# A second shifted copy of the long convolution's input made on the chip, by VectorE

## The chip, the cores and the metric

The kernel runs on the 8 cores of one Trainium2 chip. Each core computes one of the eight sequences of the batch, with all weights, and no core talks to another. The metric is the time on the device, in microseconds, of the slowest core. A core has five engines with a queue of instructions each: TensorE (PE in the profile, matmuls), VectorE (DVE), ScalarE (ACT), GpSimd (POOL) and SyncE (SP, which only issues DMAs here). They are kept in step by semaphores: a finished instruction counts one up, and another engine's queue waits for a value.

## What is computed

One decoder block. The input, with 16 learned meta tokens in front, is RMS-normalised and projected once (1024 to 2560). The projection feeds two mixers of 512 channels, whose outputs are concatenated and projected back; a SwiGLU feed-forward part of width 2816 follows. The change lies in the second mixer:

```
xn  = rms_norm(h, pre_mix_norm)
b_gate, c_gate, h_a, glu_val, glu_gate = split(xn @ w_in)
y_a = b_gate * causal_depthwise_conv(c_gate * h_a, conv_a_w)       # 3 taps
g   = glu_val * sigmoid(glu_gate)
z   = causal_depthwise_conv(g, conv_b_w) + conv_b_bias             # 31 taps
y_b = silu(layer_norm(z))
h   = h + rms_norm(concat(y_a, y_b) @ w_out)
h   = h + rms_norm(swiglu(rms_norm(h)))
```

## The kernel before, in words

Activations lie with channels on the 128 partitions and tokens along the free dimension. The 512 channels of the long convolution are four chunks `cc` of 128, the 2048 tokens four blocks `tg` of 512. A pair is a unit `m = 4*tg + cc`, 16 in all. The first phase of the kernel goes through the units in that order.

For unit m, TensorE computes the value and the gate (`glu_v`, `glu_g`, 16 matmuls of 512 columns through the helper `proj`, L400). ScalarE takes the sigmoid (L673), and VectorE writes the product g in bf16 to `gt[m % 4]` (L868), behind the last 30 elements of the block before, the halo. The convolution of the unit runs on TensorE three units later (`conv`, L465, `AHEAD = 3`): 32 matmuls, each of which treats 32 channels with four taps at once. For that, the partitions of `g4[m % 4]` hold four copies of g: group `s4` of 32 partitions holds the 32 channels shifted by `s4` tokens, for each of four quarters `q` of the chunk. Three copies come by DMA: SP writes g to `gd` in HBM (`write_g`, L347) and, after the product of the next unit is written, reads it back three times (`read_g`, L358). The fourth, `s4 = 3`, is made by GpSimd in four copies of 32x540 (`copy_g`, L278). GpSimd then copies the halo within `gt` (L283), for which VectorE's product four units later waits. TensorE's `conv` waits for all reads and copies. ScalarE takes the result out of PSUM (L683, L690), and VectorE adds sums for the layer norm (`ln_add`, L888 and L892).

Beside the units, in the same queues, the next block's input is prepared. ScalarE computes statistics of x (L650 to L659), VectorE normalises each tile of 128 tokens (`x_norm`, L841), TensorE transposes it (`x_tr`, L407), and VectorE copies the transposed tile to `xnT` (`x_copy`, L851). TensorE starts block `tg` only when all four tiles of it are in `xnT`. The units at which this is done are written out in `X_AT = {1: 1, 2: 4, 3: 8}`: for block t VectorE norms two tiles ahead of the product of unit `X_AT[t]+1` and two behind it, copies two tiles behind the product of the unit after that, and the other two behind the product of unit `X_AT[t]+3` (for t = 1, all four in unit 3). The x tiles are thus handled by VectorE in units 2 and 3, 5 to 7, and 9 to 11.

Later phases do the short convolution with the rest of the layer norm (119 to 218 us in the profiled execution), the output projection, and the feed-forward part. There, TensorE's work stands ready most of the time.

Of the kernel before, what the change touches and what calls it, by code (L numbers as in the profile page):

```python
# [28 lines left out]
NRG = 4  # L29
AHEAD = 3  # L30
NM = 8
G4W = 512 + 4 * (NM - 1)
# [3 lines left out]
def build_nc():  # L36
# [31 lines left out]
    def sem(name):  # L68
        return root.enter_context(nc.semaphore(name))
# [82 lines left out]

    s_ident, s_ones, s_zero = sem("s_ident"), sem("s_ones"), sem("s_zero")
    s_mask, s_w4, s_row = sem("s_mask"), sem("s_w4"), sem("s_row")
    s_gc, s_gh = sem("s_gc"), sem("s_gh")

    s_xtr, s_gbc = sem("s_xtr"), sem("s_gbc")
    s_bv, s_bg, s_bz = sem("s_bv"), sem("s_bg"), sem("s_bz")
# [63 lines left out]
    def pool_prog(pool):  # L222
# [41 lines left out]
        def copy_g(m):  # L264
            pool.wait_ge(s_glu, m + 1)
            if m == 0:
                pool.wait_ge(s_w4, 4)
            else:
                pool.wait_ge(s_gh, min(m, 12))
            if m < 4:  # L270
                pool.wait_ge(s_glum, m + 1)
                pool.wait_ge(s_zero, NRG)
            else:
                pool.wait_ge(s_bz, m - 3)
            for q in range(4):
                if 4 * m + q > 0:
                    pool.wait_ge(s_gc, 4 * m + q)
                pool.tensor_copy(g4[m % NRG][96:128, q, :],  # L278
                                 gt[m % NRG][32 * q:32 * q + 32, 18:18 + G4W]).then_inc(s_gc, 1)
            if m < 12:  # L280
                pool.wait_ge(d_gw[m % NRG], 16 * (m // 4 + 1))
                pool.wait_ge(s_gc, 4 * m + 4)
                pool.tensor_copy(gt[m % NRG][:, 15:GOFF], gt[m % NRG][:, 527:527 + 31]).then_inc(s_gh, 1)  # L283

        for m in range(8):
# [37 lines left out]
    def sp_prog(sp):  # L323
        def load_x(i):
            if i >= NXS:
                sp.wait_ge(s_xn, i - NXS + 2)
            sp.dma_start(out=ystage[:, i % NXS, :], in_=x_d[i * 128:(i + 1) * 128, :]).then_inc(d_x[i % NXS], 16)

        sp.dma_start(out=grow, in_=gains_d[0:1, :]).then_inc(d_ga, 16)
        sp.dma_start(out=meta_sb, in_=meta_d).then_inc(d_meta, 16)  # L330
        for i in range(4):
            load_x(i)
        sp.dma_start(out=cw[:, :], in_=cw_d).then_inc(d_cw, 16)
        sp.dma_start(out=parT[:, :, :].rearrange("p c k -> p (c k)"), in_=par_d).then_inc(d_par, 16)
        sp.wait_ge(d_x[1], 16)
        for i in range(4, 8):
            load_x(i)


        def write_g(m):  # L340
            cc, tg = m % 4, m // 4
            sp.wait_ge(s_glu, m + 1)
            if tg == 0:
                sp.wait_ge(s_glum, cc + 1)
                sp.wait_ge(s_zero, NRG)
            c0 = 0 if tg == 0 else GOFF
            sp.dma_start(out=gd[cc, :, c0 + 512 * tg:GOFF + 512 * (tg + 1)],  # L347
                         in_=gt[m % NRG][:, c0:GOFF + 512]).then_inc(d_gw[m % NRG], 16)


        def read_g(m):
            cc, tg = m % 4, m // 4
            sp.wait_ge(d_gw[m % NRG], 16 * (m // NRG + 1))
            if m >= NRG:
                sp.wait_ge(s_bz, m - NRG + 1)
            for s4 in range(3):
                u0 = 15 + tg * 512 + s4
                sp.dma_start(out=g4[m % NRG][32 * s4:32 * s4 + 32, :, :],  # L358
                             in_=gd[cc, :, u0:u0 + G4W].rearrange("(q c) u -> c q u", q=4)).then_inc(d_g4[m % NRG], 16)

        for m in range(NU):
            write_g(m)
            if m >= 1:
                read_g(m - 1)

            if m < 8:
                load_x(8 + m)
        read_g(NU - 1)
        sp.wait_ge(s_xn, NT + 1)
        sp.dma_start(out=gain_a[:, :], in_=gains_d[2:3, :].partition_broadcast(128)).then_inc(d_ga, 16)  # L370
        sp.dma_start(out=gain_b[:, :], in_=gains_d[1:2, :].partition_broadcast(128)).then_inc(d_gb, 16)
        sp.wait_ge(s_post, 2 * NT)
        sp.dma_start(out=gain_b[:, :], in_=gains_d[3:4, :].partition_broadcast(128)).then_inc(d_gb, 16)

        def xn2_tr(i):
            sp.wait_ge(s_fn, i + 1)
            sp.dma_start_transpose(out=xn2T[:, :, (i - 8) * 128:(i - 7) * 128], in_=xn[i % 2][:, :]).then_inc(
                d_tr[i % 2], 16)

        sp.wait_ge(s_bu, 2 * NF)  # L380
        xn2_tr(8)
        xn2_tr(9)
        for i in range(NT):
            if 10 + i < NT:
                xn2_tr(10 + i)
            if i < NT - 1:
                sp.wait_ge(s_res, 2 * i + 2)
                sp.dma_start(out=out_d[i * 128:(i + 1) * 128, :], in_=h[:, i, :]).then_inc(d_out, 16)
            else:
                for dh in range(2):  # L390
                    sp.wait_ge(s_res, 2 * i + dh + 1)
                    sp.dma_start(out=out_d[i * 128:(i + 1) * 128, dh * 512:(dh + 1) * 512],
                                 in_=h[:, i, dh * 512:(dh + 1) * 512]).then_inc(d_out, 16)
        sp.wait_ge(d_out, 16 * (NT + 1))


    def pe_prog(pe):
# [55 lines left out]
        def conv(m):  # L453
            cc = m % 4
            pe.wait_ge(s_w4, cc + 1)
            pe.wait_ge(d_g4[m % NRG], 48 * (m // NRG + 1))
            pe.wait_ge(s_gc, 4 * m + 4)
            if m >= 2:
                pe.wait_ge(s_zb, m - 1)
                pe.wait_ge(s_sq, m - 1)  # L460
            else:
                pe.wait_ge(s_glum, 3 + m)
            for k in range(NM):
                for q in range(4):
                    mm = pe.matmul(banks[6 + m % 2][32 * q:32 * q + 32, :], w4[:, 4 * cc + q, k, :],  # L465
                                   g4[m % NRG][:, q, 4 * k:4 * k + 512], start=(k == 0), stop=(k == NM - 1))
            mm.then_inc(s_bz, 1)
# [350 lines left out]
    def dve_prog(dve):  # L818
# [43 lines left out]
        def glu(m):  # L862
            dve.wait_ge(s_sig, m + 1)
            dve.wait_ge(s_bv, m + 1)
            if m >= NRG:
# [2 lines left out]
            dve.tensor_tensor(out=gt[m % NRG][:, GOFF:GOFF + 512], in0=banks[m % 2][:, :], in1=tmpA[m % 2][:, :],  # L868
                              op=ALU.mult).then_inc(s_glu, 1)

        def glu_meta(cc):
            dve.wait_ge(s_sigm, cc + 1)
            dve.wait_ge(s_bvm, cc + 1)
            dve.tensor_tensor(out=gt[cc][:, 30:GOFF], in0=bank_meta(cc, 0), in1=sig_meta[:, cc, :],
                              op=ALU.mult).then_inc(s_glum, 1)
# [19 lines left out]
        for m in range(NU):  # L895
# [7 lines left out]
            for t in range(1, NG):  # L903
                if m == X_AT[t] + 1:
                    x_norm(4 * t + 3)
                    x_norm(4 * t + 4)
                if m == X_AT[t] + 2:
                    x_copy(4 * t + 1)
                    x_copy(4 * t + 2)
                if m == (X_AT[t] + 2 if t == 1 else X_AT[t] + 3):  # L910
                    x_copy(4 * t + 3)
                    x_copy(4 * t + 4)
            if m >= AHEAD:
                ln_add(m - AHEAD)

# [196 lines left out]
```

## Time and profile before

| what | us |
|---|---|
| timed runs: median (lowest to highest of 3) | 739.82 (736.58 to 740.58) |
| the profiled execution: its time | 736.3 |
| its span, slowest core (6) | 734.8 |
| spans of the 8 cores | 729.8 to 734.8 |
| TensorE busy | 708.1 (96%) |
| VectorE busy | 293.4 (40%) |
| ScalarE busy | 235.2 (32%) |
| GpSimd busy | 151.1 (21%) |

The profile is of one execution, on the slowest core. A span reaches from a core's first to its last instruction; the execution's own time has 1.5 us more around it. A busy share is a mean over phases with different limits: in a stretch where VectorE is busy all the time, its 40% over the span say nothing. In the timelines an instruction's duration counts to the end of its last write, and the next one can start some 0.08 us earlier than that, so durations in a row overlap a little. "Idle before" is time in which the engine waited, and behind the arrow stands what ended the wait.

### The profile page before, as it was taken

Reading aid. Unit: us, or ns where it says so; the run is one execution under the profiler, and the core shown is the slowest. Engines: PE = TensorE matmul, PEld = TensorE weight load, DVE = VectorE, ACT = ScalarE, POOL = GpSimd, SP = SyncE. Lnnn points to the kernel's source line nnn. Section 1 sums busy time; section 2 is a strip of 40 time slices with the busy share of each in tenths; the row PEclk is TensorE's granted clock in tenths of the full one; section 3 lists DMA queues with packets and bytes.
Section 4 is the critical chain, followed back from the end, with each engine's and each line's share of the span. In section 5 each row is a group of like instructions: output and inputs, shape, how many; then the busy total and the mean of one; then the engine's idle time right before and its main releaser. Section 6 shows DMA issues by size and latency. Waiting matters only on the chain.

```text
span 734.8 us, 11367 instructions; the slowest of 8 cores (729.8 to 734.8 us)
## 1 busy us (share of the span) xinstructions
PE 708.1 (96%) x3860; PEld 324.8 (44%) x3860; DVE 293.4 (40%) x487; ACT 235.2 (32%) x483; POOL 151.1 (21%) x247
## 2 busy tenths in 40 slices
PE   3989999999999999999999999999999999999996
PEld 2434444444444544444444444444444444444442
DVE  4257553489886872211211254432221221113332
ACT  5545633565446652111111143212111111112111
POOL 3666573001003322222221100000111111000000
PEclk9999999999999999999999999999999999999999
DMA  8965776145226999777764542213544544301111
GB/s 199 201 174 150 167 145 152 36 88 102 44 43 118 203 155 209 121 113 115 116 102 71 86 103 80 80 58 83 86 71 73 86 71 74 58 1 58 58 58 58
DMA packets 44826, 74.68 MB, mean 102 GB/s; under 512 B 12625, under 2 KB 20945, under 8 KB 44770
## 3 DMA queue, kind: packets, MB, share of 16 engines
q0 software_dynamic: 21600, 44.57, 37.3%
q1 hardware_dynamic: 23170, 29.38, 13.9%
q8 instruction: 32, 0.52, 0.3%
q14 instruction: 24, 0.20, 0.1%
HBM read 97.48 MB, written 10.53 MB: 147 GB/s over the span
## 4 chain that ended last, share of the span: by engine, by line
PE 88%; DVE 3%; issue 3%; ACT 2%; DMA 2%; SPq 0%; DVEq 0%; ACTq 0%
PE bank L400 58%; PE bank L622 21%; PE bank L578 6%; PE bank L465 2%; DMA sb_y<-x 1%; PE bank L407 1%; DVE sb_xnT L851 1%; ACT sb_zb L650 1%; DMA sb_g4mem<-gd 1%; DVE sb_zb L841 1%; DVE sb_gt L868 0%; ACT L656 0%; DVE sb_sq L951 0%; ACT sb_tmpA L673 0%; DVE sb_h L1025 0%
## 5 line engine op out<-in xcount | busy, mean ns | idle before, releaser
L400 PE MATMUL bank<-sb_xn2T,sb_wr 128*128 128x512 bf16 x1408 | 304.2, 379 | 0.0
L400 PEld LDWEIGHTS bank<-sb_xn2T,sb_wr 128*128 128x128 bf16 x1408 | 137.6, 98 | 166.3
L1054 DVE TENSOR_TENSOR sb_actb<-bank,sb_sring 128x512 bf16<-128x512 f32 x88 | 60.8, 691 | 238.2 <-PE bank L400 236.8
L622 PE MATMUL bank<-sb_w_down,sb_actb 128*128 128x512 bf16 x704 | 152.3, 379 | 0.0
L808 ACT ACTIVATE sb_sring<-bank 128x512 f32<-128x512 f32 x88 | 52.5, 597 | 243.2 <-PE bank L400 243.1
L622 PEld LDWEIGHTS bank<-sb_w_down,sb_actb 128*128 128x128 bf16 x704 | 68.8, 98 | 83.2
L400 PE MATMUL bank<-sb_xnT,sb_wr 128*128 128x512 bf16 (+1 forms) x448 | 85.9, 350 | 0.0
L227 POOL DMA_DIRECT2D sb_wr<-w_gate x44 | 23.2, 528 | 273.3 <-PE bank L400 273.3
L400 PE MATMUL bank<-sb_xnT,sb_w_out 128*128 128x512 bf16 x256 | 62.6, 398 | 3.2 <-DVE sb_xnT L851 3.2
L400 PEld LDWEIGHTS bank<-sb_xnT,sb_wr 128*128 128x128 bf16 x448 | 38.6, 97 | 46.5 <-issue 3.1
L278 POOL COPY sb_g4mem<-sb_gt 32x540 bf16<-32x540 bf16 x64 | 52.6, 822 | 29.2 <-PE bank L465 10.7
L578 PE MATMUL bank<-sb_w_out,sb_y 128*128 128x512 bf16 x256 | 56.9, 379 | 1.4 <-DVE sb_h L1025 1.4
L779 ACT ACTIVATE sb_sq_junk<-bank 128x512 bf16<-128x512 f32 x32 | 19.1, 596 | 108.4 <-PE bank L622 108.4
L400 PEld LDWEIGHTS bank<-sb_xnT,sb_w_out 128*128 128x128 bf16 x256 | 24.4, 101 | 36.3 <-issue 12.7
L578 PEld LDWEIGHTS bank<-sb_w_out,sb_y 128*128 128x128 bf16 x256 | 24.6, 98 | 29.9 <-issue 1.8
L227 POOL DMA_DIRECT2D sb_wr<-w_up x44 | 23.2, 528 | 65.9 <-PE bank L400 64.2
L997 DVE TENSOR_TENSOR sb_t_tok<-bank,sb_gain_b 128x512 f32<-128x512 f32 x32 | 22.0, 687 | 28.7 <-ACT sb_sq_junk L779 28.7
L465 PE MATMUL bank<-sb_g4mem,sb_w 128*32 128x512 bf16 x512 | 30.6, 380 | 1.5 <-DMA sb_g4mem<-gd 1.5
L1004 DVE TENSOR_TENSOR sb_stats<-sb_stats 128x1 f32<-128x1 f32 x16 | 2.5, 158 | 60.9 <-ACT sb_sq_junk L779 60.9
L1013 DVE SCALAR_TENSOR_TENSOR sb_h<-sb_t_tok,sb_stats,sb_h 128x512 f32<-128x512 f32 x32 | 22.6, 748 | 3.1 <-DVE sb_stats L1008 3.1
L308 POOL DMA_DIRECT2D sb_h<-x x16 | 13.9, 870 | 45.9 <-DVE sb_h L1025 45.9
L1025 DVE SCALAR_TENSOR_TENSOR sb_h<-bank,sb_stats,sb_gain_b 128x512 f32<-128x512 f32 x32 | 22.5, 746 | 1.7
(95 smaller groups left out, 458.8 us busy)
## 6 DMA issues: line engine op xcount, KB each, us to landing
sb_wr<-w_gate POOLq DMA_DIRECT2D x44, 256.0 KB, 3.5
sb_wr<-w_up POOLq DMA_DIRECT2D x44, 256.0 KB, 4.5
sb_y<-x SPq DMA_DIRECT2D x16, 512.0 KB, 6.9
sb_h<-x POOLq DMA_DIRECT2D x16, 512.0 KB, 7.9
out<-sb_h SPq DMA_DIRECT2D x15, 512.0 KB, 2.6
sb_g4mem<-gd SPq DMA_DIRECT2D x48, 135.0 KB, 3.9
sb_w_down<-w_down POOLq DMA_DIRECT2D x22, 256.0 KB, 6.6
sb_wr<-w_in POOLq DMA_DIRECT2D x12, 256.0 KB, 4.6
```

The lines of the kernel that those rows point to most:

```text
L227: pool.dma_start(out=wring[n % NWR][:, :, :].rearrange("p k e -> p (k e)"), in_=chunks[n][0]).then_inc(d_w[n % NWR], 16)
L278: pool.tensor_copy(g4[m % NRG][96:128, q, :], gt[m % NRG][32 * q:32 * q + 32, 18:18 + G4W]).then_inc(s_gc, 1)
L400: mm = pe.matmul(bank[:, 0:ncol], w[:, k, :], src[:, k, col0:col0 + ncol], start=(k == 0), stop=(k == KD - 1))
L465: mm = pe.matmul(banks[6 + m % 2][32 * q:32 * q + 32, :], w4[:, 4 * cc + q, k, :], g4[m % NRG][:, q, 4 * k:4 * k + 512], start=(k == 0), s ...
L578: mm = pe.matmul(banks[2 * (i % 3) + dh][:, :], y[:, k, i * 128:(i + 1) * 128], w_out[:, k, dh * 512:(dh + 1) * 512], start=(k == 0), stop ...
L622: mm = pe.matmul(banks[bank_d(g) + dh][:, :], actb[:, f, j * 128:(j + 1) * 128], w_down[:, f, dh * 512:(dh + 1) * 512], start=(f == 0), st ...
L779: act.activation(out=dst[:, dh * 512:(dh + 1) * 512], in_=banks[bank0 + dh][:, :], func=AF.Square, accum_out=scol(SH + 2 * i + dh)).then_i ...
L808: act.activation(out=sring[n % 2][:, :], in_=bank_a(n)[:, :], func=AF.Silu).then_inc(s_silu, 1)
L997: dve.tensor_tensor(out=t1_tok[:, cols], in0=banks[bank0 + dh][:, :], in1=gain_b[:, cols], op=ALU.mult).then_inc(s_post, 1)
L1013: dve.scalar_tensor_tensor(out=h[:, i, cols], in0=t1_tok[:, cols], scalar=scol(G_RS + i), in1=h[:, i, cols], op0=ALU.mult, op1=ALU.add).th ...
L1025: dve.scalar_tensor_tensor(out=dst[:, dh * 512:(dh + 1) * 512], in0=banks[bank0 + dh][:, :], scalar=scol(RS + i), in1=gain_b[:, dh * 512:( ...
L1054: dve.tensor_tensor(out=actb[:, f, t2 * 512:(t2 + 1) * 512], in0=bank_u(n)[:, :], in1=sring[n % 2][:, :], op=ALU.mult).then_inc(s_act, 1)
```

## The change

GpSimd keeps its copy (`s4 = 3`). The copy with `s4 = 2` is now made by VectorE: a new `copy_g(m)` stands in its queue behind the product of unit m and behind what is done there for the x tiles, and ahead of `ln_add(m - 3)`. It waits for VectorE's own product, and from unit 4 on for the convolution of unit m - 4, which read the same buffer; then it issues four copies of 32x540 bf16, from partitions 32q to 32q+31 of `gt` to partitions 64 to 95 of `g4`. SP reads only two copies from `gd`. TensorE's `conv` waits for the two reads, VectorE's four copies and GpSimd's four; GpSimd's halo copy waits for VectorE's copies too.

```diff
--- before.py
+++ after.py
@@ -152,7 +152,7 @@
 
     s_ident, s_ones, s_zero = sem("s_ident"), sem("s_ones"), sem("s_zero")
     s_mask, s_w4, s_row = sem("s_mask"), sem("s_w4"), sem("s_row")
-    s_gc, s_gh = sem("s_gc"), sem("s_gh")
+    s_gc, s_gh, s_gv = sem("s_gc"), sem("s_gh"), sem("s_gv")
 
     s_xtr, s_gbc = sem("s_xtr"), sem("s_gbc")
     s_bv, s_bg, s_bz = sem("s_bv"), sem("s_bg"), sem("s_bz")
@@ -280,6 +280,7 @@
             if m < 12:
                 pool.wait_ge(d_gw[m % NRG], 16 * (m // 4 + 1))
                 pool.wait_ge(s_gc, 4 * m + 4)
+                pool.wait_ge(s_gv, 4 * m + 4)
                 pool.tensor_copy(gt[m % NRG][:, 15:GOFF], gt[m % NRG][:, 527:527 + 31]).then_inc(s_gh, 1)
 
         for m in range(8):
@@ -353,7 +354,7 @@
             sp.wait_ge(d_gw[m % NRG], 16 * (m // NRG + 1))
             if m >= NRG:
                 sp.wait_ge(s_bz, m - NRG + 1)
-            for s4 in range(3):
+            for s4 in range(2):
                 u0 = 15 + tg * 512 + s4
                 sp.dma_start(out=g4[m % NRG][32 * s4:32 * s4 + 32, :, :],
                              in_=gd[cc, :, u0:u0 + G4W].rearrange("(q c) u -> c q u", q=4)).then_inc(d_g4[m % NRG], 16)
@@ -453,7 +454,8 @@
         def conv(m):
             cc = m % 4
             pe.wait_ge(s_w4, cc + 1)
-            pe.wait_ge(d_g4[m % NRG], 48 * (m // NRG + 1))
+            pe.wait_ge(d_g4[m % NRG], 32 * (m // NRG + 1))
+            pe.wait_ge(s_gv, 4 * m + 4)
             pe.wait_ge(s_gc, 4 * m + 4)
             if m >= 2:
                 pe.wait_ge(s_zb, m - 1)
@@ -868,6 +870,18 @@
             dve.tensor_tensor(out=gt[m % NRG][:, GOFF:GOFF + 512], in0=banks[m % 2][:, :], in1=tmpA[m % 2][:, :],
                               op=ALU.mult).then_inc(s_glu, 1)
 
+
+        def copy_g(m):
+            dve.wait_ge(s_glu, m + 1)
+            if m < 4:
+                dve.wait_ge(s_glum, m + 1)
+                dve.wait_ge(s_zero, NRG)
+            else:
+                dve.wait_ge(s_bz, m - 3)
+            for q in range(4):
+                dve.tensor_copy(g4[m % NRG][64:96, q, :],
+                                gt[m % NRG][32 * q:32 * q + 32, 17:17 + G4W]).then_inc(s_gv, 1)
+
         def glu_meta(cc):
             dve.wait_ge(s_sigm, cc + 1)
             dve.wait_ge(s_bvm, cc + 1)
@@ -910,6 +924,7 @@
                 if m == (X_AT[t] + 2 if t == 1 else X_AT[t] + 3):
                     x_copy(4 * t + 3)
                     x_copy(4 * t + 4)
+            copy_g(m)
             if m >= AHEAD:
                 ln_add(m - AHEAD)
```

## Rows read from the trace of the kernel before

**Rows 1.** The page's first part: busy us (share of the span) and instructions by engine.

```profile
PE 708.1 (96%) x3860; PEld 324.8 (44%) x3860; DVE 293.4 (40%) x487; ACT 235.2 (32%) x483; POOL 151.1 (21%) x247
```

**Rows 2.** TensorE's waits, whole span: total us, times, longest.

```profile
PE bank L400 <- DVE sb_xnT L851: 3.2, 3, 1.1
...
PE bank L465 <- DMA sb_g4mem<-gd: 1.5, 2, 1.2
```

**Rows 3.** TensorE's timeline: start us, us, line, tiles, count, [idle before <-releaser].

```profile
44.26 1.21 PE L407 MATMUL bank<-sb_ident_b,sb_zb 128*128 128x128 bf16 x16 [1.77 <-DVE sb_xnT L851]
46.52 5.30 PE L400 MATMUL bank<-sb_xnT,sb_w_out 128*128 128x512 bf16 x16 [1.05 <-DVE sb_xnT L851]
...
68.75 1.08 PE L407 MATMUL bank<-sb_ident_b,sb_zb 128*128 128x128 bf16 x16
...
72.76 3.61 PE L400 MATMUL bank<-sb_xnT,sb_w_out 128*128 128x512 bf16 x16 [1.05 <-DVE sb_xnT L851]
...
97.50 3.61 PE L400 MATMUL bank<-sb_xnT,sb_w_out 128*128 128x512 bf16 x16 [1.05 <-DVE sb_xnT L851]
...
126.28 1.91 PE L465 MATMUL bank<-sb_g4mem,sb_w 128*32 128x512 bf16 x32 [1.17 <-DMA sb_g4mem<-gd]
```

**Rows 4.** VectorE's timeline, first group of x tiles (36 to 46 us).

```profile
39.95 2.88 DVE L841 SCALAR_TENSOR_TENSOR sb_zb<-sb_y,sb_stats,sb_gain_a 128x1024 bf16<-128x1024 f32 x2
```

**Rows 5.** VectorE's timeline, second group of x tiles.

```profile
62.35 2.85 DVE L841 SCALAR_TENSOR_TENSOR sb_zb<-sb_y,sb_stats,sb_gain_a 128x1024 bf16<-128x1024 f32 x2
65.13 1.11 DVE L888 TENSOR_TENSOR sb_zs<-sb_zs,sb_zb 128x512 f32<-128x512 f32 x1
66.16 1.11 DVE L892 TENSOR_TENSOR sb_zz<-sb_zz,sb_sq 128x512 f32<-128x512 f32 x1
67.20 0.68 DVE L868 TENSOR_TENSOR sb_gt<-bank,sb_tmpA 128x512 bf16<-128x512 f32 x1
67.80 1.27 DVE L851 COPY sb_xnT<-bank 128x1024 bf16<-128x1024 bf16 x2
...
69.59 1.11 DVE L892 TENSOR_TENSOR sb_zzr<-sb_zz,sb_sq 128x512 fp32r<-128x512 f32 x1
...
71.23 1.27 DVE L851 COPY sb_xnT<-bank 128x1024 bf16<-128x1024 bf16 x2
```

**Rows 6.** By stretch: us; PE, PEld, DVE, ACT, POOL busy; granted clock, DMA share, GB/s.

```profile
59.40:72.80 13.40, 12.35 (x128) 6.42 (x127) 13.10 (x15) 6.28 (x10) 8.50 (x11) 1.00 0.51 124
84.00:97.50 13.50, 12.45 (x128) 6.32 (x127) 13.15 (x15) 6.39 (x10) 8.72 (x10) 1.00 0.54 112
...
47.00:48.00 1.00, 1.00 (x4) 0.31 (x3) 0.00 (x0) 0.00 (x0) 0.84 (x2) 0.50 0.91 247
```

**Rows 7.** VectorE: two rows of its timeline, two by form (busy, mean ns, idle).

```profile
148.44 0.16 DVE L936 COPY sb_xn<-sb_xn 128x2 bf16<-128x2 bf16 x1
148.50 0.68 DVE L982 TENSOR_TENSOR sb_y<-bank,sb_tmpB 128x512 bf16<-128x512 f32 x1
...
L868 DVE TENSOR_TENSOR sb_gt<-bank,sb_tmpA 128x512 bf16<-128x512 f32 x16 | 11.0, 685 | 24.0 <-ACT sb_tmpA L673 19.1 <-POOL sb_gt L283 4.9
...
L848 DVE COPY sb_xnT<-bank 128x128 bf16<-128x128 bf16 x1 | 0.2, 226 | 0.6 <-PE bank L407 0.6
```

**Rows 8.** VectorE's add and GpSimd's copy: ns min/median/max; then GpSimd's timeline.

```profile
L888 DVE TENSOR_TENSOR sb_zs<-sb_zs,sb_zb x4: 679/1114/1114, 65.1 to 149.7; 128x512 f32<-128x512 f32 x4
...
L278 POOL COPY sb_g4mem<-sb_gt x64: 627/635/1445, 29.3 to 121.7; 32x540 bf16<-32x540 bf16 x64
...
40.50 4.36 POOL L278 COPY sb_g4mem<-sb_gt 32x540 bf16<-32x540 bf16 x4 [0.31 <-POOL sb_gt L283]
...
45.51 2.92 POOL L278 COPY sb_g4mem<-sb_gt 32x540 bf16<-32x540 bf16 x4 [0.31 <-POOL sb_gt L283]
...
62.75 5.02 POOL L278 COPY sb_g4mem<-sb_gt 32x540 bf16<-32x540 bf16 x4 [4.87 <-DVE sb_gt L868]
```

**Rows 9.** The chain of waits near 120 us: start us, us, what.

```profile
120.49 5.34 DMA sb_g4mem<-gd
```

## The prediction

> **What bounds the kernel now.** I read four views, in this order. The busy shares say that TensorE works for 96% of the span [rows 1], so only two things move the end: work added to TensorE, or a stall of TensorE. TensorE's waits [rows 2] name the stalls: 3.2 us behind VectorE's x copies into `xnT` (L851), three times, and only 1.5 us behind the reads of the shifted copies, which are what the change makes fewer of. TensorE's own timeline [rows 3] places them. It sits idle before 44.26 and before 46.52 us (1.77 + 1.05), 1.05 us before 72.76 and 1.05 us before 97.50, each time for an x copy; the wait for a shifted copy is 1.17 us, before 126.28. From there on, phase after phase, TensorE is full, so a shift made here reaches the end.
>
> VectorE's timeline ahead of two of those stalls [rows 5] is without a gap: from 62.35 to 72.5 us each instruction starts as the one before it ends. By stretches [rows 6] VectorE is busy for 13.10 of the 13.40 us from 59.4 to 72.8, and 13.15 of the 13.50 from 84.0 to 97.5; TensorE leaves 1.05 us of each. In these stretches VectorE sets the time. The first group (36 to 46 us) is the same: two norms of 2.88 us, then the products, then four x copies for which TensorE waits [rows 3, 4].
>
> **What the change removes.** 16 of 48 reads from `gd`, one per unit. Fewer issues on SP and 32 of 48 landings to wait for. What it can return is the wait before 126.28: 1.17 us on this core, where one read flew 5.34 us [rows 9]. The chain passes through the second issue of that unit, which stays; I take 0.5 us back, bounds 0 and 1.2. The other 0.3 us that TensorE waited for reads [rows 2] I count at nothing.
>
> **What it adds.** Sixty-four copies of 32x540 bf16 on VectorE, four after each unit's product. What they cost depends on where they fall. Units 0, 1, 3, 4, 7, 8 and 11 to 15 end in idle time of VectorE, or run where TensorE takes each product two units later; I cost them at nothing. Their cover is VectorE's idle time before L868, 24.0 us in all [rows 7]. On the path lie five sets: unit 2 (between the norms and the x copies that TensorE awaits at 44.26), units 5 and 6 (after the norms ending near 65.1, and after the x copies begun at 67.80), and units 9 and 10, the same pattern 24.7 us later. Twenty copies.
>
> **Duration of one.** No row has this copy. A two-element copy on VectorE occupies the engine 0.06 us (148.44 to 148.50, though it reads 0.16: starts come about 0.08 earlier than ends) [rows 7]. A bf16 copy of 1024 elements from PSUM takes 0.60 start to start (two in 1.27), one of 128 reads 226 ns [rows 5, 7]; that slope, 0.51 ns per element, gives 540 elements 0.35. One element per 1.04 ns, about what the f32 add of 512 has (0.68 alone, less its ends) [rows 8], would be 0.63. So the ends are 0.06 and 0.63, the nearest row says 0.35. Since this copy reads SBUF and not PSUM, and has one source, I take 0.21, the middle between 0.06 and 0.35.
>
> The Trainium skill speaks to this twice. "VectorE: DVE Perf Modes", section "Mode 2×_1P", wants operands on 4 bytes for packed pairs; the source here starts at element 17, an odd one, so by it the copy would move two elements per cycle, an estimate of 0.35 us. "Vector Engine (DVE) Microarchitecture Reference", section "Performance modes — why throughput varies by op and dtype", holds that alignment changes nothing and that a copy within SBUF moves four, an estimate of 0.21. No row here decides; the twenty copies would differ by 2.8 us, 750.3 by the one and 747.5 by the other.
>
> **What it costs beside GpSimd.** The rows show a second price. L888, an add with both inputs in SBUF, takes 679 ns at its fastest and 1114 ns at the median [rows 8]; the long ones lie where GpSimd runs its shifted copies, as at 65.13 and 66.16, under GpSimd's four from 62.75 to 67.77 [rows 5, 8]. Products and x copies, which read PSUM, stay at 0.68. GpSimd's copy takes 627 ns alone and up to 1445. So the two engines take turns, and a turn of GpSimd costs VectorE some 0.43 us. Whether a one-source copy takes part is shown by no row; bounds: nothing, and 0.43 for each of the twenty. That VectorE and GpSimd share one pair of ports, held for a whole instruction, and that fast copies use it, is in the Trainium skill, "SBUF — State Buffer", section "Who interferes with whom"; the row on L888 agrees for adds.
>
> I take it that the copies take part. Four of GpSimd's copies alone take 2.92 us [rows 8], so they start some 0.76 us apart, and they hold the turn for 0.43, so two VectorE copies of 0.21 fit between turns: four copies take 0.84 and two turns, 1.7 us. Unit 2: +1.7 (its copies start near 42.8, when the two norms end [rows 4]; GpSimd is amid its own four, from 40.50 to 44.86 [rows 8], and what VectorE did next, products and x copies, paid no turn). Unit 5: 0.84 of copies; three turns where before there were two (those L888 and L892 paid), +1.3. Unit 6: 0.84, three or four turns where L892 paid one, +1.4. Units 5 and 6 together +2.7; units 9 and 10 likewise +2.7. TensorE takes nearly all of it: x copy and transpose alternate, with 0.3 us of slack before 68.75, after which TensorE catches up only into a longer wait at 72.76. Sum 1.7 + 2.7 + 2.7 = 7.1 us.
>
> Waits: VectorE's new waits (its own product, unit m-4's convolution) are met when it reaches them, as TensorE issues that convolution before the gate that the product needed. GpSimd's halo copy waits for VectorE; queued behind it are the next unit's copies and, from unit 8, weight loads. It may come 2 us later; the product that needs it is four units (over 20 us) off.
>
> **Clock.** After the first group's stalls the granted clock fell to 0.50 (47 to 48 us), and sixteen matmuls that take 3.61 us at 72.76 took 5.30 [rows 3, 6]: 1.7 us at 1.2 instead of 2.4 GHz. Before 72.76 and 97.50 TensorE now stands idle 1.05 us and the clock stays; with 2.7 more each is like the first group's 2.8. I count one fall of the two, 1.7 us; bounds 0 and 3.4.
>
> **Sum.** 7.1 + 1.7 − 0.5 = +8.3 us. On the profiled execution's own time, 736.3 (span 734.8 and 1.5 around it), 744.6. The median of the timed runs is 739.8, 3.5 above the profiled one, with runs from 736.6 to 740.6; the same step on it gives 748.1. As the profiled one lies near the lowest, I say 747.5.
>
> **Rivals.** (a) Slow copies: 0.63 each, one port, no turns. Unit 2 +2.5; units 5 and 6 +5.0, less the three turns that L888 and L892 no longer pay (1.3), +3.8; again +3.8; both clock falls +3.4; −0.5: +13, or 752. For it: the odd start. Against: VectorE's PSUM copies already run at twice that rate. Chance 0.15. (b) Cheap copies: 0.21 each, no turns, no fall: 4.2 − 0.5 = +3.7, or 743.5. For it: no row shows a one-source operation taking turns. Chance 0.2. (c) Covered copies: VectorE is not what TensorE waits for, since x copies wait on the transposes or ScalarE's statistics, and the copies slip into that slack (under 0.5 us). Speaks for it: most of VectorE's idle time before L868 ends with ScalarE [rows 7]. Against: the gapless ten microseconds after. +0 to +1.7, or 740.5. Chance 0.08. (d) Faster: the read relief decides. If the landings carry the end of the first phase on the slowest core, with only two landings the 1.2 us before 126.28 goes, and the copies hide as in (c): 738.5, more only if the clock no longer falls at 47 us (1.7), 736.8. It decides as soon as the five sets together cost TensorE under 1.2 us, that is under 0.06 per copy, the two-element copy's. Chance 0.03. (e) The change doesn't do what it says, as copies that cross partition quarters could run as several passes, far above 0.63: 760 and more, 0.02. The forecast keeps 0.52.
>
> **How the numbers follow.** What a measurement here can tell from no change is about 0.5%, 3.7 us. Slower by more: the forecast, (a), (e), nearly all of the forecast's range, and half of (b): 0.78. Same: the rest of (b), (c) and a part of the forecast's and (d)'s: 0.19. Faster: 0.03. The range: 742 takes in most of (b), 753 takes in (a).
>
> **What would show it.** In the changed profile: the 32x540 copy's duration on VectorE (a row of 0.28 to 0.3 with its tail, stretched to 0.6 to 0.7 beside GpSimd); VectorE busy for 16 us ahead of the second and third long wait, and those waits 2.5 to 3 us instead of 1.05; the stall before 44.26 longer by 1.7; granted clock 0.50 after one of them; GpSimd's copies longer than before in the mean. Wrong if the waits for L851 stay near 3.2 us in total, if TensorE's path passes through GpSimd's halo copy, or if a copy takes 0.63 or more.

## The result, and the profile after

The changed kernel takes 751.0 us (median of 4 timed runs, 749.8 to 753.0) against 739.1 before: a ratio of 1.0185, 95% interval 1.0164 to 1.0206, or +11.9 us between the medians. The two figures differ, since 11.9 us are 1.6%: only four runs of the kernel before (736.6 to 740.6) stand behind its median, and in a series of the experiments below, where its median is 737.6, a kernel that does the same on the path loses 13.2 us. In some executions half of the chip shows a lower granted clock and the time is up to 19% longer; these are left out of every ratio, and out of the medians given for the experiments. The forecast was 747.5, within 742 to 753. The profiled execution took 751.06 us, with spans of 745.7 to 749.5 on the cores; its slowest core is core 1, which had been core 6 before.

The first rows are from the page of the changed kernel: busy us by engine, and two groups (busy, mean ns, idle before). Line numbers have moved by up to 15: L853 is the x copy, L870 the product, L902 and L906 the sums, L882 the new copy.

```profile
PE 712.7 (95%) x3860; PEld 326.6 (44%) x3860; DVE 325.9 (43%) x551; ACT 235.8 (31%) x483; POOL 146.6 (20%) x247
...
L278 POOL COPY sb_g4mem<-sb_gt 32x540 bf16<-32x540 bf16 x64 | 45.4, 709 | 40.3 <-DVE sb_gt L870 23.2
L882 DVE COPY sb_g4mem<-sb_gt 32x540 bf16<-32x540 bf16 x64 | 35.7, 558 | 3.3 <-DVE sb_gt L870 0.8
```

TensorE is busy 4.6 us longer with the same 3860 matmuls [rows 1], a first sign that it ran at the lower clock for longer; VectorE has 32.5 us more. A new copy takes 558 ns in the mean. GpSimd's copies, of which I had expected longer ones, became shorter: 709 ns where they took 822.

TensorE's waits (total us, times, longest) and the starts of its timeline that answer to [rows 2, 3]:

```profile
PE bank L408 <- DVE sb_xnT L853: 7.8, 3, 4.8
PE bank L401 <- DVE sb_xnT L853: 7.5, 3, 3.2
```

```profile
47.92 1.86 PE L408 MATMUL bank<-sb_ident_b,sb_zb 128*128 128x128 bf16 x16 [4.79 <-DVE sb_xnT L853]
50.84 5.43 PE L401 MATMUL bank<-sb_xnT,sb_w_out 128*128 128x512 bf16 x16 [1.05 <-DVE sb_xnT L853]
...
74.85 1.21 PE L408 MATMUL bank<-sb_ident_b,sb_zb 128*128 128x128 bf16 x16 [1.49 <-DVE sb_xnT L853]
...
81.22 5.30 PE L401 MATMUL bank<-sb_xnT,sb_w_out 128*128 128x512 bf16 x16 [3.20 <-DVE sb_xnT L853]
...
111.47 5.30 PE L401 MATMUL bank<-sb_xnT,sb_w_out 128*128 128x512 bf16 x16 [3.20 <-DVE sb_xnT L853]
```

The reader is to see three things. The stall ahead of the first transposes is 4.79 us where it was 1.77. The stalls ahead of the two later blocks are 3.20 where they were 1.05, each with another 1.49 ahead of its transposes. And the sixteen matmuls behind each of the three stalls take 5.3 to 5.4 us on this core: the clock fell behind all three, where before it fell behind the first alone [rows 3, 6], and there on five of the eight cores. Now all eight have a mean granted clock of 0.989 or 0.990, but not all in the same way. Cores 0, 1, 3 and 5 pay at all three stalls. Cores 2, 4, 6 and 7 pay at one of the two later ones, and behind the first the clock stays low for longer, so that the block there takes 5.7 to 6.6 us. Core 4 in the changed kernel:

```profile
48.10 6.36 PE L401 MATMUL bank<-sb_xnT,sb_w_out 128*128 128x512 bf16 x16 [1.05 <-DVE sb_xnT L853]
...
79.40 3.61 PE L401 MATMUL bank<-sb_xnT,sb_w_out 128*128 128x512 bf16 x16 [3.17 <-DVE sb_xnT L853]
```

VectorE's timeline of the second group, which answers to [rows 5]:

```profile
66.81 2.85 DVE L843 SCALAR_TENSOR_TENSOR sb_zb<-sb_y,sb_stats,sb_gain_a 128x1024 bf16<-128x1024 f32 x2
69.69 2.48 DVE L882 COPY sb_g4mem<-sb_gt 32x540 bf16<-32x540 bf16 x4
72.20 0.69 DVE L902 TENSOR_TENSOR sb_zs<-sb_zs,sb_zb 128x512 f32<-128x512 f32 x1
72.81 0.70 DVE L906 TENSOR_TENSOR sb_zz<-sb_zz,sb_sq 128x512 f32<-128x512 f32 x1
73.43 0.68 DVE L870 TENSOR_TENSOR sb_gt<-bank,sb_tmpA 128x512 bf16<-128x512 f32 x1
74.03 1.27 DVE L853 COPY sb_xnT<-bank 128x1024 bf16<-128x1024 bf16 x2
75.33 2.50 DVE L882 COPY sb_g4mem<-sb_gt 32x540 bf16<-32x540 bf16 x4
77.86 0.69 DVE L902 TENSOR_TENSOR sb_zsr<-sb_zs,sb_zb 128x512 fp32r<-128x512 f32 x1
78.47 0.69 DVE L906 TENSOR_TENSOR sb_zzr<-sb_zz,sb_sq 128x512 fp32r<-128x512 f32 x1
79.09 0.68 DVE L870 TENSOR_TENSOR sb_gt<-bank,sb_tmpA 128x512 bf16<-128x512 f32 x1
79.69 1.27 DVE L853 COPY sb_xnT<-bank 128x1024 bf16<-128x1024 bf16 x2
```

It is still without a gap. From the norms to the first x copies it takes 7.22 us (66.81 to 74.03), before 5.45 (62.35 to 67.80); from there to the last two 5.66, before 3.43. So +1.77 and +2.23: 4.0 us per group. A set of four copies takes 2.5 us, and the adds between sets are back at 0.69 us from 1.11, since GpSimd is through with its copies by then.

In the first group VectorE's path is its products and one set. Before (behind the norms of [rows 4]) and after:

```profile
43.44 1.27 DVE L851 COPY sb_xnT<-bank 128x1024 bf16<-128x1024 bf16 x2
```

```profile
41.02 2.84 DVE L843 SCALAR_TENSOR_TENSOR sb_zb<-sb_y,sb_stats,sb_gain_a 128x1024 bf16<-128x1024 f32 x2
43.90 2.48 DVE L882 COPY sb_g4mem<-sb_gt 32x540 bf16<-32x540 bf16 x4
...
47.09 1.28 DVE L853 COPY sb_xnT<-bank 128x1024 bf16<-128x1024 bf16 x2
```

From the norms to the x copies it takes 6.07 us, before 3.49: 2.6 us more.

Why 2.5 us shows when single copies are looked at. VectorE and GpSimd in the copies of unit 6 (start us, us):

```profile
75.18 0.63 POOL L278 COPY sb_g4mem<-sb_gt 32x540 bf16<-32x540 bf16 x1
75.33 0.64 DVE L882 COPY sb_g4mem<-sb_gt 32x540 bf16<-32x540 bf16 x1
75.94 0.63 POOL L278 COPY sb_g4mem<-sb_gt 32x540 bf16<-32x540 bf16 x1
76.00 0.73 DVE L882 COPY sb_g4mem<-sb_gt 32x540 bf16<-32x540 bf16 x1
76.71 0.64 POOL L278 COPY sb_g4mem<-sb_gt 32x540 bf16<-32x540 bf16 x1
76.76 1.06 DVE L882 COPY sb_g4mem<-sb_gt 32x540 bf16<-32x540 bf16 x2
```

```profile
50.62 0.29 DVE L882 COPY sb_g4mem<-sb_gt 32x540 bf16<-32x540 bf16 x1
L882 DVE COPY sb_g4mem<-sb_gt x64: 294/627/736, 30.2 to 137.0; 32x540 bf16<-32x540 bf16 x64
L278 POOL COPY sb_g4mem<-sb_gt x64: 627/632/1446, 30.3 to 137.7; 32x540 bf16<-32x540 bf16 x64
```

The two engines alternate, one copy each, at GpSimd's pace: GpSimd starts at 75.18, 75.94, 76.71, as it does alone, and VectorE at 75.33, 76.00 and 76.76, its first three copies stretched to over 0.6 us. The last row holds the third copy and the fourth, 1.06 us together; the fourth, behind the end of GpSimd's last, takes 0.30. Alone (50.62) a VectorE copy takes 0.29. GpSimd keeps its 0.63; VectorE pays for the sharing.

Where the time came in, by stages. From the timelines of all eight cores, before and after, I took the start of the sixteen matmuls of units 4, 8 and 12 and of the first layer-norm sum behind the last unit; the medians over the cores:

| TensorE reaches | before, us | after, us | stage longer by |
|---|---|---|---|
| unit 4 | 45.33 | 48.84 | 3.5 |
| unit 8 | 71.15 | 79.68 | 5.0 |
| unit 12 | 96.26 | 109.44 | 4.7 |
| first layer-norm sum | 138.03 | 152.01 | 0.8 |

All of it, 14.0 us on the median core of these two executions, comes in ahead of 152 us, and nearly all in the three groups of x tiles. The cores also part VectorE's share from the clock's. From unit 8 to unit 12 the stage grew by 4.0 us on cores 2 and 4, whose clock stayed up behind the stall ahead of unit 8, and by 5.6 or 5.7 on cores 3, 5 and 7, where it fell: 4.0 for VectorE's path, 1.7 for the clock. On the other three, where it fell too, it grew by 4.4 to 5.5.

### The profile page after: what moved, and what is told of

Read it like the earlier page. It is cut to its first block, busy times and chain, and to the rows that moved or that the text cites. A ratio compares the mean times of both kernels' runs of the same rounds, so it can differ in the third digit from the quotient of the medians.

```text
span 749.5 us, 11479 instructions; the slowest of 8 cores (745.7 to 749.5 us)
## 1 busy us (share of the span) xinstructions
PE 712.7 (95%) x3860; PEld 326.6 (44%) x3860; DVE 325.9 (43%) x551; ACT 235.8 (31%) x483; POOL 146.6 (20%) x247
## 4 chain that ended last, share of the span: by engine, by line
PE 86%; DVE 4%; issue 4%; ACT 3%; DMA 2%; DVEq 0%; SPq 0%; ACTq 0%
PE bank L401 56%; PE bank L624 20%; PE bank L580 6%; PE bank L467 2%; DMA sb_y<-x 2%; ACT sb_zb L652 1%; DVE sb_zb L843 1%; PE bank L408 1%; DVE sb_xnT L853 1%; DVE sb_gt L870 1%; ACT L658 1%; DVE sb_sq L966 0%; DVE sb_h L1040 0%; DVE sb_zsr L902 0%; DVE sb_zs L902 0%
## 5 line engine op out<-in xcount | busy, mean ns | idle before, releaser
L401 PE MATMUL bank<-sb_xnT,sb_w_out 128*128 128x512 bf16 x256 | 66.1, 414 | 7.5 <-DVE sb_xnT L853 7.5
L278 POOL COPY sb_g4mem<-sb_gt 32x540 bf16<-32x540 bf16 x64 | 45.4, 709 | 40.3 <-DVE sb_gt L870 23.2
L882 DVE COPY sb_g4mem<-sb_gt 32x540 bf16<-32x540 bf16 x64 | 35.7, 558 | 3.3 <-DVE sb_gt L870 0.8
```

What stands on the lines that cost most here:

```text
L278: pool.tensor_copy(g4[m % NRG][96:128, q, :], gt[m % NRG][32 * q:32 * q + 32, 18:18 + G4W]).then_inc(s_gc, 1)
L401: mm = pe.matmul(bank[:, 0:ncol], w[:, k, :], src[:, k, col0:col0 + ncol], start=(k == 0), stop=(k == KD - 1))
L882: dve.tensor_copy(g4[m % NRG][64:96, q, :], gt[m % NRG][32 * q:32 * q + 32, 17:17 + G4W]).then_inc(s_gv, 1)
```

## The experiments

All kernels were timed against the kernel before on the same chip; ratios are to that, and where I give a difference in us it is between medians of one series unless I say otherwise. The differences of code below are against the changed kernel. Several kernels share a form in which a set of units says who makes which copy.

**Which copies cost: off the path and on it.**

```diff
+DV = [0, 1, 3, 4, 7, 8, 11, 12, 13, 14, 15]     # first; second: [2, 5, 6, 9, 10]
-            for s4 in range(2):
+            for s4 in by_dma(m):
...
         def copy_g(m):
+            if m not in DV:
+                return
```

> VectorE makes the copy only for the eleven units that the prediction costed at nothing (0, 1, 3, 4, 7, 8, 11 to 15); units 2, 5, 6, 9, 10 get three copies by DMA, as before. Theory 'place' (a copy costs what it delays on VectorE between the norms and the x copies, nothing elsewhere): the time of the kernel before, 739 us, up to 1 less for the lighter reads near 126 us; granted clock falls once, as before. Rival 'everywhere' (the copies cost through GpSimd's halo copy, which waits for them, or through turns with GpSimd, in whatever unit): 11/16 of the 12 us, so about 747.

> The complement: VectorE makes the copy only for units 2, 5, 6, 9 and 10, the other eleven have three copies by DMA. 'Place': all of the loss, 751 us, clock 0.989 on every core. 'Everywhere': 5/16 of it, about 743.

Measured: the eleven units off the path 736.8 us, ratio 0.9989 (0.9978 to 1.0000), like the kernel before. The five on it 750.9 us, ratio 1.0176 (1.0161 to 1.0191), like the changed kernel. Forty-four copies cost nothing and twenty cost everything. "Everywhere" is out, and with it the wait of GpSimd's halo copy as a general cause. The first also bounds what the reads give back: with two reads for units 11 to 15, as in the changed kernel, it is at most 0.22% (1.6 us) below the kernel before, its ratio's middle 0.8 us.

**Turns or width.** GpSimd's copy goes by DMA, VectorE's copies stay.

```diff
-            for q in range(4):
+            for q in range(4 if m in PL else 0):     # PL = []
```

> VectorE makes its copy in all units, but GpSimd's copy goes by DMA, so three reads again and nobody to take turns with. Theory 'turns' (0.3 us of each copy is a turn of GpSimd, and before, L888 and L892 paid 0.43 each for three turns per group): copies at 0.32 us from start to start, 1.3 per set; +1.3 in the first group, +2.6 less 1.3 to 1.7 for the adds in each of the others, sum near +3.5, the clock falls fewer: 742 to 745 us. Rival 'width' (a copy takes 0.62 for its unaligned source or its change of partitions, whatever GpSimd does): copies stay at 0.62, 749 or more.

Measured: 744.1 us, ratio 1.0080 (1.0059 to 1.0100). The new copy over its 64 instances (ns min/median/max), and a set:

```profile
L906 DVE COPY sb_g4mem<-sb_gt x64: 293/295/299, 28.1 to 127.0; 32x540 bf16<-32x540 bf16 x64
...
65.65 1.27 DVE L906 COPY sb_g4mem<-sb_gt 32x540 bf16<-32x540 bf16 x4
```

Every copy takes 0.29 to 0.30 us, among them the one of the third quarter, which stays within its partitions; the copies start 0.33 apart and a set takes 1.27. "Width" is out: half of a set's 2.5 us is waiting for GpSimd. The loss is 6.4 us, where the five-unit kernel of the same series lost 13.2. I had expected 3.5 and a range to 745; the clock still fell behind all three stalls on four of the cores (0.989), behind two on three cores (0.994) and behind one on the last (0.996), which the sum had not in it. Its part of the 6.4 was not separated.

**The clock.** Spare matmuls keep TensorE busy while it waits; their results are overwritten unused.

```diff
+        def fill(m, n):
+            for k in range(n):
+                if k == 0:
+                    pe.wait_ge(s_glu, m - 1)
+                pe.matmul(banks[m % 2][:, :], wb[0][:, k % KD, :], xnT[:, k % KD, NMETA:NMETA + 512],
+                          start=True, stop=True)
...
+                if m > 0:
+                    fill(m, 4 if m == 4 else 12)
                 pe.wait_ge(s_xT, 4 * tg + 5)
...
+                    fill(m + 1, 5)
                     x_tr(4 * t + 3)
...
+                fill(4, 16)
                 x_tr(7)
```

> The changed kernel with spare matmuls (results overwritten unused) in TensorE's stalls: 16 ahead of the transposes near 48 us, 4 ahead of the block at 51, 5 and 12 ahead of the same places of the two later groups; all but the last of each lie in time that TensorE idled. Theory 'clock' (5.3 instead of 3.6 us for the sixteen matmuls behind each of three stalls is part of the loss): granted clock 1.00 through 45 to 120 us, three times 1.7 less, 746 us (up to 1 more where the spare matmuls overrun). Rival (the clock falls for something else than TensorE's idling, or the overrun eats it): 751, clock 0.989.

Measured: 744.8 us, ratio 1.0099 (1.0077 to 1.0122), 6.3 us less than the changed kernel had in its own series, and 6.1 less than the five-unit kernel in this one. The blocks behind the first and second stall and three us behind the second, with spare matmuls; then stretches behind the second and the first stall of the changed kernel. The last three columns of a stretch are granted clock, DMA share and GB/s:

```profile
48.43 3.61 PE L421 MATMUL bank<-sb_xnT,sb_w_out 128*128 128x512 bf16 x16 [0.18 <-DVE sb_xnT L886]
...
76.98 3.61 PE L421 MATMUL bank<-sb_xnT,sb_w_out 128*128 128x512 bf16 x16 [0.29 <-DVE sb_xnT L886]
77.00:80.00 3.00, 3.00 (x14) 1.35 (x15) 2.15 (x4) 0.65 (x2) 1.71 (x4) 1.00 0.77 119
```

```profile
81.00:84.00 3.00, 2.78 (x9) 1.08 (x10) 2.39 (x4) 0.67 (x2) 1.95 (x4) 0.64 0.84 239
...
51.00:54.00 3.00, 3.00 (x8) 1.03 (x7) 0.82 (x3) 0.00 (x0) 0.21 (x1) 0.50 0.25 97
```

The clock stays at 1.00 (2.4 GHz) where it was 0.64 and 0.50 in the mean, and sixteen matmuls take 3.61 instead of 5.30. Three times 1.7 is 5.1; transposes at 48 us, 1.86 us in the changed kernel and 1.21 here, add 0.6. That is 5.7 of the 6.1 to 6.3 us. The kernel before pays one such fall itself, so on the core shown, of the loss of the changed kernel the two added falls are 3.4 us and the slower transposes 0.6, a third of it.

**The odd start.** VectorE and GpSimd exchange their copies, so that VectorE's source starts at element 18.

```diff
-                dve.tensor_copy(g4[m % NRG][64:96, q, :],
-                                gt[m % NRG][32 * q:32 * q + 32, 17:17 + G4W]).then_inc(s_gv, 1)
+                dve.tensor_copy(g4[m % NRG][96:128, q, :],
+                                gt[m % NRG][32 * q:32 * q + 32, 18:18 + G4W]).then_inc(s_gv, 1)
```

> The changed kernel with the two on-chip copies swapped: VectorE makes the copy shifted by 3 (source from element 18, even), GpSimd the one shifted by 2 (source from element 17). Theory 'turns': a VectorE copy keeps 0.32 us alone and 0.62 beside GpSimd, the time stays at 751 us. Rival 'odd start' (the copy's 0.32 us, where 0.21 was forecast, is from its odd source element): copies at 0.21 alone and about 0.5 beside GpSimd, 20 of them 2.2 us less, 749 us or below.

Measured: 751.5 us, ratio 1.0165 (1.0142 to 1.0188). A set alone (start us, us):

```profile
50.00 1.27 DVE L906 COPY sb_g4mem<-sb_gt 32x540 bf16<-32x540 bf16 x4
```

1.27 us with an even start, 1.27 and 1.28 with an odd one. The start makes no difference, as the Trainium skill has it in "Vector Engine (DVE) Microarchitecture Reference", section "Performance modes — why throughput varies by op and dtype". The estimate of 0.21 us that the prediction drew from that section is not met: the copies start 0.33 apart. What else keeps them apart, when adds start before the one ahead has ended, wasn't tried.

**The same copies, in another place.** Unit 2's copies go behind the x copies of unit 3, those of 5 and 6 behind the x copies of unit 7, those of 9 and 10 behind those of 11.

```diff
-            copy_g(m)
+            for u in {2: (), 3: (2, 3), 5: (), 6: (), 7: (5, 6, 7), 9: (), 10: (), 11: (9, 10, 11)}.get(m, (m,)):
+                copy_g(u)
```

> The changed kernel with VectorE's copies of unit 2 moved behind the x copies of unit 3, of units 5 and 6 behind those of unit 7, and of 9 and 10 behind those of 11; all 64 copies stay. 'Place': no copy between the norms and the x copies, so 739 us less what L888 and L892 no longer pay in turns (GpSimd's next copies come later, as its halo copy waits): 736 to 739, clock as before. Rival (VectorE or GpSimd lack the time for the work at all, or the halo copies' wait reaches the products): a new wait of TensorE for VectorE's or GpSimd's copies or for the products, 742 or more.

Measured: 736.1 us, ratio 0.9958 (0.9941 to 0.9975), faster than the kernel before. VectorE's second group (compare [rows 5]) and TensorE behind it:

```profile
69.69 1.27 DVE L875 COPY sb_xnT<-bank 128x1024 bf16<-128x1024 bf16 x2
70.89 0.67 DVE L926 TENSOR_TENSOR sb_zsr<-sb_zs,sb_zb 128x512 fp32r<-128x512 f32 x1
71.49 0.68 DVE L930 TENSOR_TENSOR sb_zzr<-sb_zz,sb_sq 128x512 fp32r<-128x512 f32 x1
...
72.69 1.27 DVE L875 COPY sb_xnT<-bank 128x1024 bf16<-128x1024 bf16 x2
73.99 5.65 DVE L906 COPY sb_g4mem<-sb_gt 32x540 bf16<-32x540 bf16 x12
```

```profile
74.22 3.61 PE L421 MATMUL bank<-sb_xnT,sb_w_out 128*128 128x512 bf16 x16 [0.54 <-DVE sb_xnT L875]
...
98.38 3.61 PE L421 MATMUL bank<-sb_xnT,sb_w_out 128*128 128x512 bf16 x16 [0.45 <-DVE sb_xnT L875]
```

Twelve copies run in 5.65 us behind the x copies and nobody waits for them. The add L930 at 71.49, which paid a turn in the kernel before (1.11 at 69.59), takes 0.68: GpSimd's halo copy now waits for VectorE's deferred copies, and GpSimd's next copies with it, so they no longer stand beside the adds. TensorE's stalls are 0.54 and 0.45 instead of 1.05. The wait that I had put down as harmless here even helps. The shorter stalls give back 1.1 us of about 3 (0.42%); where the rest lies these profiles don't show.

**Four reads in the five units, nothing on the chip.**

```diff
+DV = [0, 1, 3, 4, 7, 8, 11, 12, 13, 14, 15]
+PL = [0, 1, 3, 4, 7, 8, 11, 12, 13, 14, 15]
```

> Units 2, 5, 6, 9 and 10 get all four copies by DMA, none on the chip; the other eleven have one by VectorE and one by GpSimd. 'Turns': VectorE's adds between the norms and x copies take 0.68 instead of 1.11 us, some 1.7 us less in the second and third group, of which TensorE can take back the 1.05 it idled in each: 735 to 736 us. Rival (TensorE's 1.05 us is the latency of the last transpose and copy, not VectorE's load): no gain, 737.5 as the kernel before.

Measured: 738.4 us against 739.6 in this series, ratio 0.9982 (0.9967 to 0.9997): less than expected. Of TensorE (the last row is of core 4), and of the stretch before its long wait:

```profile
97.23 3.61 PE L421 MATMUL bank<-sb_xnT,sb_w_out 128*128 128x512 bf16 x16 [0.47 <-DVE sb_xnT L875]
...
108.94 1.91 PE L489 MATMUL bank<-sb_g4mem,sb_w 128*32 128x512 bf16 x32 [2.38 <-DVE sb_g4mem L906]
...
108.67 1.91 PE L489 MATMUL bank<-sb_g4mem,sb_w 128*32 128x512 bf16 x32 [1.51 <-DMA sb_g4mem<-gd]
```

```profile
103.00:106.50 3.50, 3.50 (x19) 1.42 (x16) 3.00 (x6) 1.27 (x2) 2.98 (x5) 1.00 0.95 193
```

The mechanism held: adds at 0.68 and stalls of 0.47 in both groups. But before the convolution of unit 10 TensorE waited 2.38 us. The row names a copy of VectorE's, but unit 10 has none, and those of the units ahead of it had long been done; the release came from elsewhere. Four reads of unit 10 had been issued from 98.24 on, with the DMA engines busy for 0.95 of the time, and I take these to be it. Core 4 bears it out: there the same wait, 1.51 us, ends with a read that was in flight for 7.96 us. These two were the slowest cores of the profiled execution; the other six did not wait there. So part of the gain was paid with another resource. The clock also stayed low for longer behind the first stall (the block at 45.19 took 5.95 us), and what each of the two is worth wasn't parted.

**Spare matmuls in the kernel before.**

```diff
+DV = []                                          # three reads, as before
+                if m > 0:
+                    fill(m, 4)
...
+                fill(4, 8)
                 x_tr(7)
```

> The kernel before with spare matmuls (unused results) in TensorE's stalls: 8 ahead of the transposes near 44 us, 4 ahead of the 46.5, 72.8 and 97.5 us blocks each. 'Clock': no fall at 47 us on any core, 1.7 us less on those where it fell, of the slowest core's time 1 to 1.7 less: 736 us. Rival (slowest cores are slow for another reason, or the spare matmuls delay the path): 738 or more.

Measured: 737.1 us against 739.6, ratio 0.9970 (0.9953 to 0.9986). On the core shown the block at 47.86 takes 3.61 us. The kernel before, too, loses about 2 us to its clock (0.3%, with an interval from 0.1 to 0.5). Taken from the 6 us that spare matmuls gave the changed kernel, that leaves the clock some 4 us of the added loss, as above.

**Narrower turns.** GpSimd copies the same bytes as half as many f32 elements.

```diff
-                pool.tensor_copy(g4[m % NRG][96:128, q, :],
-                                 gt[m % NRG][32 * q:32 * q + 32, 18:18 + G4W]).then_inc(s_gc, 1)
+                pool.tensor_copy(g4[m % NRG][96:128, q, :].bitcast(F32),
+                                 gt[m % NRG][32 * q:32 * q + 32, 18:18 + G4W].bitcast(F32)).then_inc(s_gc, 1)
```

> The changed kernel with GpSimd's copies of the same bytes as 270 elements of f32 instead of 540 of bf16 (its source starts at an even element). Theory 'turns' (a VectorE copy beside GpSimd costs its own 0.32 us and the time that GpSimd's copy holds the turn, 0.43 of its 0.63): GpSimd's copy falls to 0.35 to 0.4, its turn to about 0.2, a set of four costs 1.7 to 2.1 us instead of 2.5; five sets make 2 to 4 less: 747 to 749. Rival (a turn costs the same whatever its width): 751, copies at 0.62.

Measured: 743.7 us (median of three runs) against 737.7, ratio 1.0095 (1.0064 to 1.0126), a greater gain than expected. GpSimd's and VectorE's copies (ns min/median/max), and two sets:

```profile
L296 POOL COPY sb_g4mem<-sb_gt x64: 403/408/1249, 28.3 to 129.0; 32x270 f32<-32x270 f32 x64
...
L906 DVE COPY sb_g4mem<-sb_gt x64: 293/396/511, 28.2 to 128.5; 32x540 bf16<-32x540 bf16 x64
...
66.78 1.80 DVE L906 COPY sb_g4mem<-sb_gt 32x540 bf16<-32x540 bf16 x4
...
71.75 1.59 DVE L906 COPY sb_g4mem<-sb_gt 32x540 bf16<-32x540 bf16 x4
```

GpSimd's copy fell from 632 to 408 ns, VectorE's beside it from 627 to 396 in the median, a set from 2.5 to 1.6 to 1.8 us. The price of a turn follows the width of GpSimd's copy. The step holds too: GpSimd's copies now start 0.54 us apart (67.15, 67.69), and VectorE's at 66.78, 67.21, 67.74 and 68.29, again one for each. Five sets, 0.7 to 0.9 us shorter each, are some 4 us. Shorter stalls (2.3 instead of 3.2 us) also kept the clock up on more of the blocks (0.991 to 0.994 on the cores), to which I put down the rest of the gain.

**Put together.** The copies behind the x tiles and narrow; then also with spare matmuls.

```diff
+            for u in {2: (), 3: (2, 3), 5: (), 6: (), 7: (5, 6, 7), 9: (), 10: (), 11: (9, 10, 11)}.get(m, (m,)):
+                copy_g(u)
+                pool.tensor_copy(g4[m % NRG][96:128, q, :].bitcast(F32), ...)
+                    fill(m, 4 if m == 4 else 2)      # second kernel only
...
+                fill(4, 8)                           # second kernel only
```

> VectorE's copies behind the x copies (as in e6) and GpSimd's copies as 270 f32. 'Turns': the adds between norms and x copies pay less than 1.11, TensorE's wait before the blocks of 72 and 97 us shrinks below 0.5: 735 to 736 us. Rival (nothing left to gain there, since the last transpose and copy take 0.45 us anyway): 736, as e6.

> As e10, with spare matmuls (unused results) in TensorE's stalls: 8 ahead of the transposes near 44 us, 4 ahead of the block at 46, 2 ahead of those of 72 and 97 us. 'Clock': no fall of the granted clock at 47 us, 1.7 us less than e10 on the cores where it fell: 734 us. Rival (the slowest core's time is set elsewhere, or the spare matmuls push the block back by as much): as e10.

Measured, against 737.7: 733.2 us, ratio 0.9947 (0.9927 to 0.9966), and 732.8 us, ratio 0.9939 (0.9921 to 0.9957). The two can't be told apart by these intervals, so spare matmuls on top are not shown to help, though in the timelines they do what was expected: the start of unit 12 is at 94.22 us in the median core without and 92.86 with them. Both kernels beat the one before by half a per cent.

## The prediction, point by point

**What bounds the kernel.** Right. VectorE set the time in the three groups of x tiles; moving the copies out of them removes the loss, and copies in the eleven other units cost nothing that these runs can show.

**What the change gives back.** I took 0.5 us. The row that it rested on (1.17 us before 126.28) is gone in the changed profile, but before, too, only three cores waited for a read in that part (0.5 to 1.2 us); the eleven-unit kernel bounds it between 0 and 1.6 us. Not refuted, not resolved.

**The duration of a copy: missed.** I took 0.21 us from start to start. The copy's own row, 0.29, came out as forecast, but copies start 0.33 apart: they don't overlap by 0.08 as the adds and the x copies do, on which I had modelled them. The nearest row, 0.35, would have been the better choice than the middle between it and the lower end.

**Turns with GpSimd: right in kind, missed in size.** One-source copies within SBUF do take turns here. I priced a set of four at 0.84 and two turns, 1.7 us; it takes 2.5. This is the term that failed, and it hangs on the one before: two copies of 0.21 begin within the 0.33 us that GpSimd leaves between its turns, two of 0.33 don't. So, as I read it, each VectorE copy waits for one of GpSimd's: 0.33 and a turn of 0.43 make 0.76, the period of GpSimd's copies, and VectorE falls into step with it. The step is in the rows; that it comes about by this arithmetic is my inference. With measured sizes the groups are 2.6, 4.0 and 4.0, against 1.7, 2.7 and 2.7. A slip added to it: by my own counts unit 6 was 0.84 and two or three turns more, 1.7 to 2.1, where I wrote 1.4, so that the three groups should have been forecast at 7.7 to 8.5 us and not 7.1.

The Trainium skill's rule in "SBUF — State Buffer", section "Who interferes with whom", says that the engine that issues second fully blocks until the first is done. For one VectorE copy the trace agrees: issued at 75.33 beside GpSimd's of 75.18 to 75.81, it takes 0.64 us and alone 0.29; that in a series it is VectorE that pays (2.5 instead of 1.3 us a set) and GpSimd hardly at all (2.92 us as when alone) is what this case's rows add.

**The clock: missed by one.** I counted one more fall, with an upper bound of two; on the core shown and on three others both later stalls cost it. That is 3.4 us instead of 1.7, and 0.6 more because the transposes ahead of unit 4 now run in the fall as well. On the other four cores one of the two later stalls cost it, and the fall behind the first stall lasted longer than on the first four.

**The sum.** 7.1 became 10.6, the clock 1.7 became 4.0, 0.5 was returned or somewhat more: +14 on the profiled execution, where 14.8 was measured (751.06 less 736.3), and +11.9 on the medians. The forecast of 8.3 was too small in two of its terms, and in the same direction, so that the time came out near the upper end of the range. That it lies inside is in part luck: I had drawn the range up to 753 to take in rival (a), whose mechanism is not the one found.

**Rivals.** (a), slow copies with one port, gave 752, nearer to the measured time than my forecast, for another reason: the copy did take 0.62 beside GpSimd, but as 0.33 and a wait. Without GpSimd it doesn't, which (a) would have had. The time alone could not tell the two apart; one run without GpSimd's copies did. (b), (c), (d) and (e) are out: a turn was paid, the copies were not covered, the reads decided nothing, and the change did what it says.

**What I named as signs.** Waits of 2.5 to 3 us: 3.20. Stall ahead of the transposes longer by 1.7: by 3.0 on the core shown. GpSimd's mean copy longer: shorter, 709 instead of 822 ns. A VectorE copy of 0.63 or more was to show me wrong: the median is 0.627 and the longest 0.736, but only beside GpSimd, and alone it takes 0.29. GpSimd's long copies, up to 1446 ns, stand beside norms and adds; with VectorE's copies put in between, I take it that fewer of its copies meet these.

## What to carry to other kernels

Work moved to an engine that is 40% busy can cost nothing or everything by its place in the queue: here the same 64 copies are 1.9% slower ahead of the x copies and 0.4% faster behind them. When VectorE and GpSimd each ran a series of short copies within SBUF, the pair went at GpSimd's pace, one copy each (every 0.76 us, and 0.54 with narrower elements); price such a series by its period, not by copies that fit into gaps, and make the other engine's copies narrower where the bytes allow it. And a stall on TensorE can cost more than its length: behind most of the long ones here sixteen matmuls took 5.3 us instead of 3.6.

## What I had not expected of the hardware

Consecutive 32x540 bf16 copies on VectorE start 0.33 us apart though each reads 0.29, whether the source starts at an even or an odd element and whether or not the copy changes partitions; adds of 0.68 start 0.60 apart. GpSimd's copy takes 632 ns for 540 bf16 elements and 408 for the same bytes as 270 f32. And GpSimd loses nothing beside VectorE's short copies, while beside norms of 1.28 us its copy reads up to 1.45.
